# Tokens as the stationary operand in the last stages of a two-layer hybrid encoder, with a fold of two half sums

## The chip, the cores and the metric

One Trainium2 chip, all 8 of its cores, one program on each. Each core computes 64 of the 512 output tokens and reads every weight itself; there is no traffic between cores. The metric is the device time in microseconds of the slowest core.

## The reference

Two layers, each with a feed-forward block, a mixer and a second feed-forward block, around a residual stream of width 1024. The inner width of the feed-forward blocks is 2816. All is float32.

```python
for i in range(DEPTH):                                    # DEPTH = 2
    h_res = h_res + 0.5 * swiglu(rms_norm(h_res, ffn1_norm[i]), ffn1_w_in[i], ffn1_w_out[i])
    h = rms_norm(h_res, mix_norm[i])
    proj = h @ w_in[i]                                    # conv GLU in | q | k | v | gate logits
    y_a = conv_module(proj[..., :o_conv], conv_w[i], conv_b[i], conv_ln_g[i],
                      conv_ln_b[i], conv_w_out[i])        # GLU, depthwise conv of 31, LayerNorm, silu, matmul
    q = rms_norm(proj[..., o_conv:o_q].reshape(B, L, N_Q_HEADS, HEAD_DIM), q_norm[i])
    ...
    y_b = window_sink_attention(q, k, v, attn_sinks[i]) @ attn_w_out[i]
    gates = jax.nn.sigmoid(proj[..., o_v:] + gate_bias[i])
    merged = gates[..., :D_MODEL] * y_a + gates[..., D_MODEL:] * y_b
    h_res = h_res + merged @ w_out[i]
    h_res = h_res + 0.5 * swiglu(rms_norm(h_res, ffn2_norm[i]), ffn2_w_in[i], ffn2_w_out[i])
return h_res[:, N_META:]
```

## The kernel before

Features lie on the 128 partitions, tokens in the free dimension. A core holds 208 tokens: two chunks of 64 before its own (the window reaches back that far), its own 64, and 16 meta tokens. Each stage needs fewer of them than the stage before; from layer 1's mixer on most products are made for the 64 own tokens alone, its conv input for 94, its keys and values for 144.

The work of TensorE is a list, UNITS, made by list_units. A unit is one weight load of 16 blocks of 128x128 (1024 KB, 8 KB for each partition) or, for the feed-forward output, of 11 blocks (704 KB), and the products with it. Kinds and their order: `in` (22 units of a feed-forward block, gate and up columns side by side), `out` (8 tiles in two parts), and in a mixer `glu`, `k`, `q`, `v`, `gate`, `att`, `conv`, `merge` in the order of MIXER. Stages are numbered 0 to 3 for the four feed-forward blocks (LAST = 3) and 0, 1 for the two mixers. Every engine walks through this list in order, each with its own instructions for a unit, and the order of work on every engine is written out there; semaphores tie them together: `w_in` (weights landed), `used` (TensorE is done with a unit's weights), `taken` (its sums were read out of PSUM, so the bank is free).

SyncE issues all weight loads in the order of the list into a ring of slots, 10 at first, later 18; a load waits until the unit that had the slot before is done (L463 to L469). The sums of a unit go to one of three banks of `po` in turn (in the plain feed-forward stages to six banks, with `pscore` and `ptr`); a unit waits for the `taken` of the unit that used its bank.

`products` (L853 is its matmul) makes a unit's products with a weight block stationary and the tokens streaming. For the kinds in NARROW, those with few tokens, it takes each 128x128 block as two halves of 64 columns one after the other, which write to partitions 0 to 63 and 64 to 127. In the value unit (`token_values`, L925) it is the other way about: tokens are stationary and 256 weight columns stream.

VectorE then takes the sums out of PSUM: `in` multiplies by the inverse norm into `gu` (L1275), ScalarE makes silu (L635), GpSimd the product into the inner tile (L537); `q` and `gate` go through `empty` (L1151), `att` and `conv` into the gates (L1352, L1356), `merge` and `out` into the residual (L1361, L1300). After the last gate unit come, in this order: the mean over the convolved channels (GpSimd's sums, L499, then a product with ones on TensorE, L937), VectorE's centring (L1231), ScalarE's squares (L734), the variance likewise after the second `att` unit, the scaling (L1238) and ScalarE's silu (L741), for which the first `conv` unit waits. During q, v and gate units ScalarE also scales taps of the convolution (L723), which GpSimd adds up (L512); VectorE works on other taps (L1179).

Of the kernel before, what the change touches and what calls it, by code (L numbers as in the profile page):

```python
# [35 lines left out]
P = 128  # L36
# [46 lines left out]
NARROW |= {(kind, 2 * DEPTH - 1) for kind in ("in", "out")}  # L83
# [18 lines left out]
CONV_AFTER, MEAN_AFTER, VAR_AFTER = ("gate", KD - 1), ("gate", KD - 1), ("att", 1)  # L102
TAPS_PER_STEP = {"glu": 10, "k": 10, "q": 8, "v": 10, "gate": 10}
# [12 lines left out]
def list_units():  # L116
# [25 lines left out]
PLAIN_IN, PLAIN_OUT = (1, 2, 3), (1, 2, 3)  # L142
SPLIT_UNITS = [u for u, w in enumerate(UNITS) if (w.kind == "in" and w.at not in PLAIN_IN)
# [32 lines left out]
for _u, _w in enumerate(UNITS):  # L176
    GROUP_OF[_u] = _n
    _n += not (_w.kind == "out" and _w.part == 0)


def list_banks():

    banks, before, last, turn = {}, {}, [-1] * WIDE_BANKS, 0
    for u, w in enumerate(UNITS):
        if w.kind == "in":
# [37 lines left out]
def build(nc, x, norm_gains, params, qk_gain, sinks, key_mask, token_mask, full, halves_w, out):  # L223
    ctx = ExitStack()
    with ctx:
# [25 lines left out]
        kmask = sb("kmask", [P, 2, KEYS])  # L251
# [38 lines left out]
        def mixer_buffers(l, at):  # L290
# [5 lines left out]
                      ("qsq", [P, NKV, wm, 2]), ("y", [P, KD, wm]))  # L296
            return MixerBuffers(*(sb(f"{name}{l}", shape, at=at) for name, shape in shapes))
# [3 lines left out]
        wide.close()  # L301
        mb.append(mixer_buffers(1, ctx))
        more_wts[3:3] = [sb(f"slot_m{n}", [P, BLOCKS, P]) for n in range(3)] + [slot_x]
# [22 lines left out]
        low_done, gu_done = sem("low_done"), sem("gu_done")  # L326
# [39 lines left out]

        def results(u, w, tiles=2):

            return bank(u, w, tiles)
# [72 lines left out]
        def _(sp):  # L442
# [27 lines left out]
            for q in range(KD // 2):  # L470
                sp.wait_ge(taken, GROUP_OF[UNIT_OF["out", LAST, 2 * q + 1, 1]] + 1)
# [6 lines left out]
        def _(pool):  # L478
# [62 lines left out]
            for u, w in enumerate(UNITS):  # L541
                kind, at, i = w.kind, w.at, w.i
                if kind == "in":
# [4 lines left out]
                elif kind == "out":  # L548
                    if i == 0 and w.part == 0 and at not in PLAIN_IN:
                        gated(at, KF - 1)  # L550
                    if w.part and at < LAST:
                        n = next_norm(kind, at)
                        add_square(("norm", n), i, width(NORM_COLS[n]))
                elif kind == "merge":
# [15 lines left out]
        def _(act):  # L570
# [15 lines left out]
            def inner_hi(s, t):  # L586
# [4 lines left out]
                func(hw[:, t, 0:n], hf[:, t % 2, 0:n], ACT.Copy).then_inc(hh_done, 1)  # L591

# [168 lines left out]
            for u, w in enumerate(UNITS):  # L761
# [3 lines left out]
                if kind == "in" and at in PLAIN_IN:  # L765
# [17 lines left out]
                elif kind == "out":  # L783
# [4 lines left out]
                    if at == LAST:  # L788
                        continue
# [8 lines left out]
                elif kind == "k":  # L798
                    key_squares(at)
                elif kind == "q":  # L800
                    query_squares(at, i)
                if (kind, i) == KEY_SUMS_AFTER:
                    key_root(at)
                if kind == "merge":
                    n = next_norm(kind, at)
                    act.wait_ge(taken, GROUP_OF[u] + 1)
                    for m in (2 * i, 2 * i + 1):
                        operand_hi(n, m)
                        squares(n, m)
# [14 lines left out]
                if kind == "gate":  # L824
# [19 lines left out]
        def _(pe):  # L844
            mm = nc.tensor.matmul

            def products(u, dst, blocks, operand, begin=True, last=True, before=None):
# [7 lines left out]
                return ins  # L855

# [192 lines left out]
            for u, w in enumerate(UNITS):  # L1049
                kind, at, i = w.kind, w.at, w.i  # L1050
                if kind in ("in", "out"):
                    (wide_unit if u in SPLIT_OF else plain_unit)(u, w)
                    continue
                pe.wait_ge(taken, GROUP_BEFORE[u] + 1)
                pe.wait_ge(w_in[SLOT_OF[u]], 16 * USE_OF[u])
# [4 lines left out]
                if (kind, i) == ("glu", 0):  # L1060
# [7 lines left out]
                if kind == "v":  # L1068
# [6 lines left out]
                if (kind, i) == ("glu", 0):  # L1075
# [12 lines left out]
                if (kind, i) == VAR_AFTER:  # L1088
                    stat(("var", at), CONV_W[at])


        @block.vector
        def _(dve):
# [145 lines left out]

            for h in range(2):  # L1240
# [17 lines left out]
            ts(nsink[:, :], sink[:, :], -1.0, None, ALU.mult).then_inc(par_done, 1)  # L1258
            for a in (0, HD):
                nc.vector.tensor_copy(mask16[a:a + 1, :, :], kmask[a:a + 1]).then_inc(mask_done, 1)  # L1260
                nc.vector.memset(pick16[a:a + 1, :], 1.0).then_inc(mask_done, 1)
            dve.wait_ge(par_done, 3)

            for u, w in enumerate(UNITS):
# [3 lines left out]
                if kind == "in" and at in PLAIN_IN:  # L1268
# [207 lines left out]
```

## Time and profile before

| | us |
|---|---|
| median of three runs | 825.01 (823.39 to 825.95) |
| profiled execution | 830.72 |
| its span, core 7, the slowest | 829.2 |
| TensorE busy in the span | 773.4 (93%) |
| weights read by a core | 210.92 MB, 255 GB/s over the span |

The spans of the eight cores go from 817.6 to 829.2 us. The page shows core 7. A matmul of fp32 operands stands in the profile as two records, each with a weight load (PEld). A wait "issue" is one for which the profile shows no semaphore. The granted clock is a share of TensorE's full 2.4 GHz: 1.00 is that level, 0.5 the lower one of 1.2 GHz, and a mean over a stretch lies between.

### The profile page before, as it was taken

The numbers are of one execution on the slowest core, as the hardware profiler recorded it, in microseconds if no ns is written. First come the engines' busy times: TensorE is split into PE (matmuls) and PEld (weight loads), VectorE is DVE, ScalarE is ACT, GpSimd is POOL, SyncE is SP. The second block draws the span as 40 slices with busy tenths as digits, with TensorE's granted clock in tenths as the row PEclk, the third lists the DMA queues.
The fourth block names the chain that finished last, engine by engine and source line by source line (L and its number), as shares of the span: only waits on it lengthen the run. The fifth ranks groups of instructions, "written<-read, shape, count | busy, mean of one in ns | idle before, by whom it ended". The sixth has DMA issues, their size and how long they took to land.

```text
span 829.2 us, 23339 instructions; the slowest of 8 cores (817.6 to 829.2 us)
## 1 busy us (share of the span) xinstructions
PE 773.4 (93%) x8832; PEld 750.6 (91%) x8832; DVE 314.8 (38%) x799; ACT 293.3 (35%) x744; POOL 186.3 (22%) x411
## 2 busy tenths in 40 slices
PE   4999999999999989999999999999998898668888
PEld 4999999999988889999999999999997677668878
DVE  4888877633846943211111111111116364211100
ACT  5656655424677853020000020000026685111100
POOL 4111111212666660111110011110004445011110
PEclk9999999999999999999999999999999887877889
DMA  8999446989845457998558999667999979988850
GB/s 246 335 343 318 158 160 199 305 272 300 241 149 195 154 181 267 303 340 301 179 179 277 334 345 301 189 192 241 324 342 339 342 249 296 324 267 292 277 205 17
DMA packets 34497, 213.05 MB, mean 257 GB/s; under 512 B 5330, under 2 KB 5588, under 8 KB 14548
## 3 DMA queue, kind: packets, MB, share of 16 engines
q1 hardware_dynamic: 34068, 211.20, 77.2%
q8 instruction: 72, 1.18, 0.6%
q10 hardware_dynamic: 320, 0.36, 0.1%
q14 instruction: 37, 0.30, 0.1%
HBM read 210.92 MB, written 0.26 MB: 255 GB/s over the span
## 4 chain that ended last, share of the span: by engine, by line
PE 85%; issue 7%; DVE 3%; ACT 2%; POOL 1%; DMA 1%; ACTq 0%; SPq 0%; DVEq 0%; POOLq 0%
PE po L853 42%; PE pscore L853 13%; PE ptr L853 7%; PE po L879 6%; PE pscore L879 4%; PE po L881 3%; PE pscore L881 2%; PE ptr L879 2%; PE po L925 2%; POOL acc L499 1%; ACT tapped L723 1%; PE ptr L881 1%; DMA resid<-in_x 1%; DVE pstat L1179 1%; PE pstat L937 1%
## 5 line engine op out<-in xcount | busy, mean ns | idle before, releaser
L512 POOL TENSOR_TENSOR cv<-cv,tapped 128x174 f32<-128x174 f32 (+1 forms) x240 | 98.3, 446 | 94.3 <-ACT tapped L723 94.1
L635 ACT ACTIVATE sg<-gu 128x144 f32<-128x144 f32 (+2 forms) x88 | 27.9, 320 | 191.4 <-DVE gu L1275 191.3
L853 PE MATMUL po<-xg,wts 128*128 128x144 f32 (+2 forms) x608 | 84.7, 300 | 0.0
L853 PE MATMUL po<-xc,wts 128*64 128x64 f32 (+2 forms) x1344 | 77.7, 249 | 6.8 <-issue 6.8
L1107 DVE TENSOR_TENSOR wlo<-wts,whi 128x2048 fp32r<-128x2048 f32 (+1 forms) x37 | 74.1, 2004 | 24.2 <-ACT whi L579 24.0
L853 PEld LDWEIGHTS po<-xg,wts 128*128 128x128 f32 x608 | 82.3, 190 | 0.8
L853 PEld LDWEIGHTS po<-xc,wts 128*64 128x64 f32 (+1 forms) x1344 | 75.5, 158 | 8.3 <-issue 7.9
L723 ACT ACTIVATE tapped<-ub,prm 128x174 f32<-128x174 f32 (+1 forms) x240 | 78.8, 387 | 5.2 <-POOL cv L512 2.0
L579 ACT ACTIVATE whi<-wts 128x2048 fp32r<-128x2048 f32 (+1 forms) x37 | 62.5, 1688 | 25.6 <-PE po L881 11.5
L602 ACT ACTIVATE sq<-resid 128x144 f32<-128x144 f32 (+2 forms) x48 | 14.3, 323 | 149.8 <-DVE resid L1361 58.6
L853 PE MATMUL pscore<-xc,wts 128*128 128x144 f32 (+1 forms) x608 | 56.1, 274 | 6.3 <-issue 6.2
L1179 DVE SCALAR_TENSOR_TENSOR pstat<-ub,prm,pstat 128x174 f32<-128x174 f32 (+1 forms) x232 | 61.3, 340 | 0.3 <-issue 0.2
L853 PEld LDWEIGHTS pscore<-xc,wts 128*128 128x128 f32 (+1 forms) x608 | 54.5, 181 | 6.7 <-issue 6.7
L879 PE MATMUL po<-xw,whi 128*128 128x416 f32 x184 | 58.3, 378 | 1.7 <-DVE wlo L1116 1.7
L537 POOL TENSOR_TENSOR hp<-sg,gu 128x144 f32<-128x144 f32 x44 | 21.4, 489 | 150.8 <-ACT sg L635 150.8
L499 POOL TENSOR_TENSOR acc<-acc,sq 128x144 f32<-128x144 f32 (+3 forms) x48 | 31.2, 649 | 106.4 <-ACT sq L602 103.0
L881 PE MATMUL po<-xw,wlo 128*128 128x208 f32 x184 | 48.5, 264 | 0.0
L853 PE MATMUL po<-xc,slot_m 128*64 128x64 f32 (+2 forms) x768 | 41.2, 252 | 5.7 <-issue 5.7
L1275 DVE TENSOR_TENSOR gu<-po,rms 128x288 f32<-128x288 f32 (+1 forms) x30 | 12.1, 402 | 89.5 <-PE po L853 89.5
L853 PEld LDWEIGHTS po<-xc,slot_m 128*64 128x64 f32 (+1 forms) x768 | 40.0, 159 | 6.3 <-issue 6.3
L879 PEld LDWEIGHTS po<-xw,whi 128*128 128x128 f32 x184 | 35.7, 194 | 2.4 <-issue 2.2
L537 POOL TENSOR_TENSOR hf<-sg,gu 128x208 f32<-128x208 f32 x22 | 15.7, 715 | 92.1 <-ACT sg L635 92.1
(239 smaller groups left out, 1437.2 us busy)
## 6 DMA issues: line engine op xcount, KB each, us to landing
wts<-in_full SPq DMA_DIRECT2D x106, 1024.0 KB, 10.4
wts<-in_halves_w SPq DMA_DIRECT2D x44, 704.0 KB, 4.9
slot_h<-in_full SPq DMA_DIRECT2D x28, 1024.0 KB, 7.8
slot_m<-in_full SPq DMA_DIRECT2D x16, 1024.0 KB, 10.2
slot_h<-in_halves_w SPq DMA_DIRECT2D x9, 704.0 KB, 5.1
slot_m<-in_halves_w SPq DMA_DIRECT2D x8, 704.0 KB, 5.7
slot_x<-in_full SPq DMA_DIRECT2D x5, 1024.0 KB, 11.2
slot_x<-in_halves_w SPq DMA_DIRECT2D x3, 704.0 KB, 4.2
```

The costliest lines, as they stand in the source:

```text
L499: tt(acc[:, 0:w], first if m == 1 else acc[:, 0:w], tile, ALU.add).then_inc(acc_done, 1)
L512: tt(mb[l].cv[:, j, 0:w], mb[l].cv[:, j, 0:w], mb[l].tapped[:, n % TAPPED, 0:w], ALU.add).then_inc(tap_added, 1)
L537: tt(dst, sg[:, n % 2, 0:w], gu[:, n % 2, 1, 0:w], ALU.mult).then_inc(h_done, 1)
L579: func(whi[:, s % SPLIT_SLOTS, 0:w.blocks, :], weights(u)[:, 0:w.blocks, :], ACT.Copy).then_inc(hi_done, 1)
L635: func(sg[:, n % 2, 0:w], gu[:, n % 2, 0, 0:w], ACT.Silu).then_inc(silu_done, 1)
L723: func(mb[l].tapped[:, n % TAPPED, 0:w], src, ACT.Identity, scale=scale).then_inc(tap_scaled, 1)
L853: ins = mm(dst[f, :], weights(u)[:, b, f], operand(k), start=begin and n == 0, stop=last and n == len(blocks) - 1, skip_group_check=True)
L879: mm(dst[:, 0:2 * c], whi[:, s, b, :], operand[:, k, 0:2 * c], start=begin, stop=False, skip_group_check=True)
L881: ins = mm(dst[:, 0:c], wlo[:, s, b, :], operand[:, k, 0:c], start=False, stop=last, skip_group_check=True)
L925: ins = mm(b[r, at:at + n], normed(3 * l + 1, k, slice(a, z)), wt[:, k, :], start=k == 0, stop=k == KD - 1, skip_group_check=True)
L1107: tt(wlo[:, s, 0:n, :], weights(u)[:, 0:n, :], whi[:, s, 0:n, :].bitcast(F32), ALU.subtract)\
L1179: tap_step[j] = step(stt(partial, src, scale, partial, ALU.mult, ALU.add))
```

## The change

In layer 1's mixer (queries 0 to 2, all gates, all attention outputs, conv outputs 0 to 2, merge 0 to 2) and in the last feed-forward block, tokens become the stationary operand and weights stream. A unit in the list BY_TOKEN (43 of them) multiplies, for each of the 8 feature tiles k, the 128x64 tokens with 256 weight columns; even k goes to partitions 0 to 63, odd k to 64 to 127 of the same 256 columns of a bank. ScalarE copies these sums to SBUF (`ev`, two slots), and TensorE multiplies them with `fold`, two identities of 64 one above the other: that adds the two halves and turns the result back to features on partitions. The folded tile lies in the next 128 columns of the same bank, and VectorE takes it from there.

TensorE issues the fold of a unit behind the next unit's products; VectorE's step (`take`) and what ScalarE and GpSimd do with its result come one or two units later in their lists. The 16 `out` units of the last block become 11 units `last` of 1024 KB, each with two inner tiles against all 1024 output columns; the sums of all 11 stay in the banks `ptr` and `pov`, and at the end four copies, folds and residual steps follow, then the four output transfers. `y` of layer 1 shares its memory with the convolved tiles, and layer 1's silu after the convolution moves from the second to the third `att` unit in ScalarE's list. The weights' layout in DRAM follows. Layer 0 and the third feed-forward block keep their work; `take` holds the steps that stood in VectorE's loop.

```diff
-NARROW |= {(kind, 2 * DEPTH - 1) for kind in ("in", "out")}
+SILU_AFTER = (1, 2)
     def feed_forward(s):
         for t in range(KF):
             add("in", s, t)
+        if s == LAST:
+            for i in range(KF // 2):
+                add("last", s, i)
+            return
...
+BY_TOKEN = [u for u, w in enumerate(UNITS) if (w.kind, w.at) in (("in", LAST), ("gate", DEPTH - 1), ("att", DEPTH - 1))
+            or (w.kind in ("q", "conv", "merge") and w.at == DEPTH - 1 and w.i < KD // 2 - 1)]
...
+        def row_sums(u):
+            return po[:, GROUP_OF[u] % BANKS, 0:2 * P]
+        def folded_at(o):
+            return po[:, o % BANKS, 2 * P:3 * P]
...
@@ SyncE, the end
-                sp.wait_ge(taken, GROUP_OF[UNIT_OF["out", LAST, 2 * q + 1, 1]] + 1)
+                sp.wait_ge(taken, group("last", LAST, 0) + q + 1)
@@ GpSimd
-                if kind == "in":
+                if at == LAST and kind in ("in", "last"):
+                    if 2 <= u - LAST0 <= KF + 1:
+                        gated(at, u - LAST0 - 2)
+                elif kind == "in":
@@ ScalarE
+                if u in TOKEN_OF:
+                    n = TOKEN_OF[u]
+                    act.wait_ge(used, u + 1)
+                    if n >= 2:
+                        act.wait_ge(folded, n - 1)
+                    token_sums(n % 2, row_sums(u))
+                if at == LAST and kind in ("in", "last"):
+                    t = u - LAST0
+                    if t == 0:
+                        root(("norm", norm_of(w)), width(STAGE_COLS[at]))
+                    if 2 <= t <= KF + 1:
+                        silu(at, t - 2)
+                    if u + 1 == len(UNITS):
+                        act.wait_ge(used, u + 1)
+                        act.wait_ge(folded, len(BY_TOKEN))
+                        for q in range(KD // 2):
+                            token_sums(q, (ptr, pov)[q // 2][:, q % 2 * 2 * P:(q % 2 + 1) * 2 * P])
...
-                if kind == "gate":
+                if u - 1 in TOKEN_OF and UNITS[u - 1].kind == "gate":
+                    gate_tanh(at, UNITS[u - 1].i)
+                if kind == "gate" and u not in TOKEN_OF:
                     gate_tanh(at, i)
...
                     root(("var", at), CONV_W[at])
                     func(bait[:, 2 * at + 1:2 * at + 2], eps1[:, :], ACT.Silu)
+                if kind == "att" and i == SILU_AFTER[at]:
                     conv_silu(at)
@@ TensorE
+            def by_token(dst, operand, k, wt, begin, last):
+                r = HALVES[k % 2]
+                return mm(dst[r, :], operand, wt, start=begin, stop=last, skip_group_check=True)
+            def fold_sums(n, slot, o):
+                pe.wait_ge(par_done, 4)
+                pe.wait_ge(ev_done, n + 1)
+                if n >= len(BY_TOKEN):
+                    pe.wait_ge(taken, o - BANKS + 1)
+                src = (ev if slot < 2 else late_ev)[:, slot % 2, :]
+                for t in range(2):
+                    ins = mm(folded_at(o)[:, t * CHUNK:(t + 1) * CHUNK], src[:, t * P:(t + 1) * P], fold[:, :],
+                             start=True, stop=True)
+                ins.then_inc(folded, 1)
+            def token_unit(u, operand, before):
+                pe.wait_ge(w_in[SLOT_OF[u]], 16 * USE_OF[u])
+                pe.wait_ge(taken, GROUP_BEFORE[u] + 1)
+                for k in range(KD):
+                    if before:
+                        before(k)
+                    wt = weights(u)[:, 2 * k:2 * k + 2, :].rearrange("p t n -> p (t n)")
+                    ins = by_token(row_sums(u), operand(k), k, wt, k < 2, k >= KD - 2)
+                return ins
+            def last_unit(u, w):
+                i = w.i
+                pe.wait_ge(w_in[SLOT_OF[u]], 16 * USE_OF[u])
+                if i == 0:
+                    pe.wait_ge(o_done, len(BATCHES[0]) + len(BATCHES[1]))
+                for half in range(2):
+                    for k in (2 * i, 2 * i + 1):
+                        pe.wait_ge(h_done, LAST * KF + k + 1)
+                        b = k % 2 * KD + half * KD // 2
+                        wt = weights(u)[:, b:b + KD // 2, :].rearrange("p m n -> p (m n)")
+                        ins = by_token((ptr, pov)[half], inner_tile(LAST, k), k, wt, k < 2, k >= KF - 2)
+                ins.then_inc(used, 1)
+                fold_unit(u - 1)
+                if u + 1 == len(UNITS):
+                    for q in range(KD // 2):
+                        fold_sums(len(BY_TOKEN) + q, q, GROUP_OF[u] + q)
...
                 if (kind, i) == VAR_AFTER:
                     stat(("var", at), CONV_W[at])
+                fold_unit(u - 1)
@@ VectorE
+                if u - 1 in TOKEN_OF:
+                    take(u - 1)
+                if at == LAST and kind in ("in", "last"):
+                    if u == LAST0:
                         inverse(("norm", norm_of(w)), width(STAGE_COLS[at]))
+                    if u + 1 == len(UNITS):
+                        for q in range(KD // 2):
+                            dve.wait_ge(folded, len(BY_TOKEN) + q + 1)
+                            r = resid[:, 2 * q:2 * q + 2, cols(MINE)]
+                            sums = folded_at(GROUP_OF[u] + q).rearrange("p (t n) -> p t n", t=2)
+                            stt(r, sums, 0.5, r, ALU.mult, ALU.add).then_inc(taken, 1)
```

## Rows read from the trace of the kernel before

**Rows 1.** Cores: span, mean granted TensorE clock.

```profile
core 3: 821.4 us, clock 0.985
...
core 7: 829.2 us, clock 0.951
```

**Rows 2.** Waits of TensorE, core 7, 600 to 829 us: total, times, longest.

```profile
PE po L853 <- issue: 25.1, 15, 3.4
PE pscore L853 <- issue: 8.6, 4, 3.1
...
PE ptr L853 <- issue: 1.5, 1, 1.5
```

**Rows 3.** Timeline, TensorE of core 7: start, length, what, records, idle before.

```profile
640.37 3.94 PE L853 MATMUL po<-xc,wts 128*64 128x64 f32 x126 [2.67 <-issue]
647.66 0.89 PE L853 MATMUL po<-xc,wts 128*64 128x64 f32 x18 [3.34 <-issue]
```

**Rows 4.** The page, parts 1 and 3: busy time and instructions; packets, MB.

```profile
PE 773.4 (93%) x8832; PEld 750.6 (91%) x8832; DVE 314.8 (38%) x799; ACT 293.3 (35%) x744; POOL 186.3 (22%) x411
...
q8 instruction: 72, 1.18, 0.6%
```

**Rows 5.** DMA queues of core 7, 712.5 to 715.6 us: packets, MB, share.

```profile
q1 hardware_dynamic: 124, 0.89, 98.0%
q8 instruction: 1, 0.02, 2.2%
```

**Rows 6.** Timeline, TensorE of core 7, three runs of narrow products.

```profile
614.15 3.93 PE L853 MATMUL po<-xc,slot_m 128*64 128x94 f32 x91
...
768.67 6.57 PE L853 MATMUL po<-xc,wts 128*64 128x64 f32 x190
...
810.28 5.24 PE L853 MATMUL pscore<-hs,wts 128*64 128x64 f32 x174
```

**Rows 7.** Chain that ended last, core 2: start, length, line, records.

```profile
642.34 3.46 PE po L925 x16
645.79 1.00 PE pov L963 x8
...
694.73 0.36 PE pstat L937 x2
```

**Rows 8.** Groups of ScalarE, core 7, 636 to 712 us: busy, mean ns.

```profile
L659 ACT ACTIVATE ptb<-ptr 80x256 f32<-80x256 f32 x4 | 1.5, 379 | 0.0
...
L836 ACT ACT_TABLE_LOAD x1 | 1.3, 1283 | 0.0
```

**Rows 9.** Timeline, GpSimd's sums for the mean, core 3, then core 7.

```profile
692.57 2.62 POOL L499 TENSOR_TENSOR acc<-acc,cv 128x64 f32<-128x64 f32 x6
...
692.30 2.62 POOL L499 TENSOR_TENSOR acc<-acc,cv 128x64 f32<-128x64 f32 x6
```

**Rows 10.** Timeline, SyncE of core 7: the last weight load.

```profile
797.85 0.33 SPq L469 DMA_DIRECT2D slot_h<-in_halves_w  x1
```

**Rows 11.** Core 7 by stretch: length, busy time by engine, clock, DMA, GB/s.

```profile
697.50:737.50 40.00, 29.73 (x775) 28.68 (x777) 8.77 (x39) 9.34 (x29) 3.84 (x12) 0.79 0.94 298
737.50:802.00 64.50, 52.81 (x1419) 51.85 (x1417) 7.39 (x25) 8.57 (x26) 7.33 (x23) 0.76 0.87 285
...
770.00:780.00 10.00, 8.88 (x266) 8.79 (x264) 1.17 (x4) 1.03 (x4) 1.46 (x5) 0.81 0.90 288
...
802.00:826.80 24.80, 22.28 (x705) 21.53 (x701) 1.86 (x8) 0.26 (x1) 0.32 (x1) 0.99 0.07 18
```

**Rows 12.** Core 3 by stretch, the same columns.

```profile
696.60:734.30 37.70, 28.06 (x776) 27.16 (x775) 8.68 (x39) 9.28 (x29) 3.83 (x12) 0.91 0.95 311
734.30:796.50 62.20, 45.88 (x1419) 44.70 (x1415) 7.29 (x25) 8.59 (x26) 7.32 (x23) 0.97 0.89 299
796.50:819.10 22.60, 22.03 (x710) 21.48 (x704) 1.87 (x8) 0.26 (x1) 0.32 (x1) 1.00 0.06 14
```

**Rows 13.** DMA issues, core 7, 560 to 830 us: KB each, us to landing.

```profile
out<-resid SPq DMA_DIRECT2D x4, 64.0 KB, 1.7
```

More of the change, by code:

```diff
@@ L177 @@
     GROUP_OF[_u] = _n
-    _n += not (_w.kind == "out" and _w.part == 0)
+    _n += not (_w.kind == "last" or _w.kind == "out" and _w.part == 0)
 def list_banks():
@@ L184, in list_banks @@
     for u, w in enumerate(UNITS):
-        if w.kind == "in":
+        if w.kind == "last":
+            continue
+        if w.kind == "in" and w.at < LAST:
             if w.i == 0 and w.at % 2:
@@ L591, in inner_hi, with token_sums, merged @@
                 func(hw[:, t, 0:n], hf[:, t % 2, 0:n], ACT.Copy).then_inc(hh_done, 1)
+            def token_sums(slot, src):
+                func((ev if slot < 2 else late_ev)[:, slot % 2, :], src, ACT.Copy).then_inc(ev_done, 1)
+            def merged(u):
+                n = next_norm("merge", UNITS[u].at)
+                act.wait_ge(taken, GROUP_OF[u] + 1)
+                for m in (2 * UNITS[u].i, 2 * UNITS[u].i + 1):
+                    operand_hi(n, m)
+                    squares(n, m)
             def operand_hi(n, m):
@@ L799, in _ @@
                     key_squares(at)
-                elif kind == "q":
+                elif kind == "q" and u not in TOKEN_OF:
                     query_squares(at, i)
+                if u - 1 in TOKEN_OF and UNITS[u - 1].kind == "q":
+                    query_squares(at, i - 1)
                 if (kind, i) == KEY_SUMS_AFTER:
                     key_root(at)
[L804 to L809, printed above, removed]
+                if u - 1 in TOKEN_OF and UNITS[u - 1].kind == "merge":
+                    merged(u - 1)
+                if kind == "merge" and u not in TOKEN_OF:
+                    merged(u)
                 if (kind, i) == KEYS_AFTER:
@@ L1050, in _ @@
                 kind, at, i = w.kind, w.at, w.i
-                if kind in ("in", "out"):
+                if kind == "last":
+                    last_unit(u, w)
+                    continue
+                if kind in ("in", "out") and u not in TOKEN_OF:
                     (wide_unit if u in SPLIT_OF else plain_unit)(u, w)
                     continue
-                pe.wait_ge(taken, GROUP_BEFORE[u] + 1)
-                pe.wait_ge(w_in[SLOT_OF[u]], 16 * USE_OF[u])
+                if u not in TOKEN_OF:
+                    pe.wait_ge(taken, GROUP_BEFORE[u] + 1)
+                    pe.wait_ge(w_in[SLOT_OF[u]], 16 * USE_OF[u])
                 c, before = operand_cols(w), None
@@ L1398, in pair, with by_row @@
         return np.concatenate([block(name, l, 0, KD, c) for c in (c0, c1)], axis=1)
+    def by_row(name, l, c0, c1):
+        return np.stack([block(name, l, 0, KD, c) for c in (c0, c1)], axis=2).reshape(P, BLOCKS, P)
     full, halves = [], []
-    for w in UNITS:
-        l, i = (w.at // 2 if w.kind in ("in", "out") else w.at), w.i
+    for u, w in enumerate(UNITS):
+        l, i = (w.at // 2 if w.kind in ("in", "out", "last") else w.at), w.i
         ffn = f"ffn{w.at % 2 + 1}"
-        if w.kind == "in":
+        if w.kind == "in" and w.at == LAST:
+            full.append(by_row(f"{ffn}_w_in", l, i * P, FF + i * P))
+        elif w.kind == "last":
+            full.append(np.concatenate([block(f"{ffn}_w_out", l, 2 * i + k, 1, m * P) for k in range(2)
+                                        for m in range(KD)], axis=1))
+        elif w.kind == "in":
             full.append(pair(f"{ffn}_w_in", l, i * P, FF + i * P))
```

124 lines of the change are left out of this document (72 added, 52 removed).

## The prediction

> **What bounds the kernel now.** Read the cores first [rows 1]: the profiled execution took 830.72 us, 829.2 of it the span of core 7, with 1.5 around it; the median of the three runs shown is 825.01, 5.7 under it. Core 7 ran at a mean granted clock of 0.951, core 3 at 0.985 and 821.4 us. So two cores are worked out below, one held and one not. The change touches only what runs from about 634 us on, where layer 1 works on 64 tokens.
>
> There TensorE is the long pole, but not by arithmetic. On core 7 it stood still for 25.1 + 8.6 + 1.5 = 35.2 us after 600 us, all under "issue", that is, with no semaphore to blame [rows 2]. The timeline gives the pattern: 126 product records, then a stop of 3.34 us [rows 3]. A record is one matmul instruction, an fp32 product is two records, and each has its weight load, so 126 to 128 records are some 256 instructions. The page counts 72 instruction packets for 2 x 8832 such instructions, 245 per packet, and the stretch that ends with one stop (712.5 to 715.6) holds exactly one packet of them, while weights fill 98% of the DMA engines [rows 4, 5]. My reading: TensorE runs out of instructions, and the next 16 KB wait behind weights. A narrow unit is 64 records, so a packet lasts two units; with its stop that is 7.3 us (640.37 to 647.66) [rows 3].
>
> Weights themselves are not late: the last load is issued at 797.85 [rows 10], and the last products end at 826.8 [rows 11].
>
> **A token unit.** Before, 16 weight blocks in two halves of 64 columns, 64 tokens streaming: 64 records. At full clock these take 5.24 / 174 = 30.1 ns each, 1.93 us a unit; at a granted clock of 0.81 (770 to 780 [rows 11]) 6.57 / 190 = 34.6 ns, 2.2 us [rows 6]. After, 8 token tiles stationary, 256 weight columns streaming: 16 records, the same columns in all.
>
> Their price is bounded by two rows. Unpaired, the value unit shows it: 16 records of 256 columns with tokens stationary, all on one half of the array, take 3.46 us, 216 ns each [rows 7]. Paired, two halves stream at once: records of 94 columns took 3.93 / 91 = 43 ns on alternate halves [rows 6], where 216 x 94/256 = 79 ns would be the unpaired price; so alternation halves it already. The new order alternates the halves too, and a second half already overlaps with a product on other data (block k of one half beside k+1 of the other). I take the paired price, 108 ns, plus half a pair at the start: 16 x 0.108 + 0.11 = **1.83 us**, 2.25 at 0.81. Bounds 1.73 and 3.46.
>
> **A fold** is new: two fp32 products, four records, stationary 128x128, 64 columns. The statistics product is of that form, in the same surroundings: two records 0.36 us at full clock. Eight records of 128x128 with two columns take 1.00 us, 0.125 each [rows 7]. So a fold is 0.36 + 2 x 0.125 = **0.61 us**, 0.75 at 0.81. From below, products alone: 4 x 0.06 = 0.24; from above, twice the pair: 0.72. I take the row of its own form.
>
> The two 0.36 us records cost 0.11 more than 2 x 0.125, as if the array were emptied once when it leaves the half tiles. The Trainium skill says that a change of tiling mode drains the engine (TensorEngine Tiling (Array Packing), Key Properties). If the way back drained it as well, 43 folds would add 5 us to the sum below; the rows show no such second gap.
>
> So a token unit is 2.44 us (3.0 at 0.81) against 1.93 (2.2) **plus its share of the stops**. It issues 40 instructions, six units to a packet, 14.6 us, twice the 7.3 us that a packet now needs: I expect no stops among token units. There are 43: queries 3, gates 8, attention out 4, conv out 3, merge 3, feed-forward in 22.
>
> **What hides the rest.** ScalarE copies 128x256 sums for each unit. The nearest row is 0.38 us [rows 8]; it lies beside the 1.83 us of the next unit, because the fold of a unit is issued behind the next unit's products. If ScalarE came late, the whole copy (0.4 us and two hand-overs) would be on TensorE's path. VectorE's step moves one unit later and waits for the fold; three banks still cover it: bank reuse asks for the step of three units before. GpSimd's product moves two units later, nobody waits. The last weights are 11 loads of 1024 KB for 16 of 704 KB, the same bytes; SP's order does not change, except that all four output transfers now wait for the end.
>
> **The sum, stretch by stretch** [rows 11, 12], core 3 first, the held core 7 behind it.
> - Queries: 6 us of stops end there [rows 3], 3 folds and the copies come in; glu units keep 128 instructions each, so some stops stay: between -4.4 and +1.6, taken -2 (-2).
> - Gates up to the mean: here ScalarE and GpSimd's taps set the pace. GpSimd's sums for the mean end at 692.57 + 2.62 = 695.2 on core 3, and the mean starts at 696.6, where the next stretch begins [rows 9, 12]. Eight copies put 3.0 us on that chain: 698.2, +1.6 (core 7: 692.3 + 2.6 + 3.0 = 697.9, +0.5). The stops vanish, but what is late next is this chain.
> - Mean to the end of merge: five units and five folds up to the first conv unit with two statistics, 9.2 + 3.1 + 1 = 13.2. One tanh falls behind the square root and may need two more table loads (1.28 us each [rows 8]) on the way to the variance; I put 1.5 of these 2.6 on the path. The rest: five more token units (9.2), the two units that stay plain (3.9) and six folds (3.7), 16.7. Together 31.4 for 37.7: -6.3 (36.2 for 40.0: -3.8).
> - Feed-forward in: 1.83 + 1 for norm and statistics + 21 x 2.44 = 54.1 for 62.2: -8.1. Core 7: 2.25 + 1.1 + 21 x 3.0 = 66.4 for 64.5: +1.9.
> - Feed-forward out: 11 units of 8 records with 512 columns, 11 x 4 x 0.43 = 18.9, and a fold, 19.5 for 22.6: -3.1 (between -5 and -1, taken -3, by whether the clock comes back as it does now).
> - The end: before, one VectorE step and one transfer, 829.2 - 826.8 = 2.4 us behind the last product. After, four copies (1.5), a fold (0.6), a VectorE step (0.3), issue and transfer (0.4 + 1.7) [rows 8, 13], some 4.7: +2.3 (+2.3).
>
> Core 3: -15.6, 805.8 us, with 1.5 around it 807. Core 7: -4.1, 825.1, with 1.5 **827**. The gain is almost wholly the stops, and a core at full clock lost most by them.
>
> Weights: core 3 received 37.7 x 311 + 62.2 x 299 = 30.3 MB in the two middle stretches [rows 12], 93 us at 311/0.95 = 327 GB/s. These stretches shrink to 85 us. The flow then reaches 8 us into the last 19.5; the slack is thin and I add 1 us. **Forecast: 808 us**, for all cores at full clock in the end stages.
>
> **Rivals.**
> (a) *The clock is held.* Core 7 had 0.79 and 0.76 in the two stretches, core 3 0.91 and 0.97 at the same work [rows 11, 12]. The stops hid that: a held core stops less. Without stops the clock counts fully, and a held core ends at 827 against the median of 825, inside what a measurement tells apart. For: one pair of cores did it in the profile. Against: the three runs lie 5 us under the profiled one. Chance 0.18.
> The Trainium skill tells of a current limit that takes a die to 13/16 of the clock (TensorE: Matmul & The Clock Gate, Seeing it yourself) and says to budget 1.95 GHz for sustained all-core matmuls. By it every core would go as core 7, 827 us. The trace agrees for core 7 (0.76 to 0.81) and not for core 3.
> (b) *Long streams don't pair.* If two halves overlap only with short streams, a record costs 216 ns: +1.63 us in each of 43 units, 70 us, and 11 x 1.72 = 19 in the last stage: **896 us, slower**. It turns from gain to loss at about 130 ns a record (17 us over 776 records). Against: pairing is as good at 94 columns as at 64. Chance 0.06.
> (c) *Folds wait for ScalarE.* 47 x 0.45 us, 829 us. The place would be feed-forward in; it decides if a copy comes later than 1.8 us behind its unit. ScalarE was 8.6 of 62.2 us busy there [rows 12]. Chance 0.08.
> (d) *The change doesn't end the stops*, since something other than instruction delivery causes them: half of core 3's 26 us of idle TensorE in the three stretches (length less busy time [rows 12]) stays, 821 us. Chance 0.08.
>
> **How the numbers follow.** Forecast 0.60, (a) 0.18, (b) 0.06, (c) 0.08, (d) 0.08. A measurement of this kernel tells about 0.3%, 2.5 us, from no change. Faster: 0.60, and 0.35 of (a), 0.3 of (c), 0.7 of (d): 0.74. Slower: (b), 0.25 of (a), 0.45 of (c), 0.1 of (d): 0.15. The rest, 0.11, is no change. The range goes from 797 (folds at 0.4 us) to 829, which takes in (a), (c), (d) and leaves out (b).
>
> **What would show it.** Token units ending 2.4 us apart in feed-forward in, 16 records some 107 ns apart at full clock; no "issue" stops there; folds of 0.6 us that wait for nothing; the mean some 1 us later; 4.7 us behind the last product. A unit of 4 us would be (b), idle before the folds with ScalarE as releaser (c), a granted clock of 0.81 on the slowest core (a). The prediction is wrong if the folds cost over 1 us or if weights become what TensorE waits for.

## The result, and the profile after

The changed kernel takes 813.18 us (median of four runs, 813.04 to 815.52) where the kernel before, on the same chip, takes 824.26 (823.39 to 825.95): 0.987 of the time, with a 95% interval of 0.9844 to 0.9895. It is faster by 1.3%. The forecast was 808, with a range of 797 to 829: 17 us less than the 825.01 it started from, of which 11 came. One of the four executions of e5 below (872.01 us), in which the cores of one die ran at a lower clock, is left out of its numbers; with it the median of e5 is 810.14, from which the expectation of e10 has its 3.0 us.

The profiled execution took 813.14 us. First the cores, span and mean granted clock; core 3 is the one that the prediction worked out at full clock, core 5 the slowest.

```profile
core 3: 808.3 us, clock 0.987
...
core 5: 811.3 us, clock 0.984
```

No core is held: the eight means lie between 0.984 and 0.991, where two of [rows 1] stood at 0.985 and 0.951. Then the waits of TensorE on core 3, from 600 us on: total, times, longest.

```profile
PE po L927 <- ACT ev L623: 5.8, 2, 5.0
...
PE pstat L1045 <- POOL acc L524: 2.7, 2, 2.1
PE po L910 <- issue: 0.8, 1, 0.8
```

The 35.2 us under "issue" of [rows 2], core 7, were 39.2 on core 3 and are down to 0.8 there. On top stands something new: folds (L927) that wait for ScalarE's copies (L623). The page of core 5 (busy time and instructions; packets, MB):

```profile
PE 778.1 (96%) x6340; PEld 706.7 (87%) x6340; DVE 314.1 (39%) x796; ACT 310.0 (38%) x793; POOL 188.9 (23%) x411
...
q8 instruction: 53, 0.87, 0.4%
```

2 x 6340 instructions came in 53 packets, 239 each, against 245 in [rows 4]. The stretches of core 3: length, busy time by engine, granted clock, DMA share, GB/s. They are gates to mean, mean to merge, feed-forward in and out, and at the end two pieces of the queries, the stretch that the forecast got wrong.

```profile
663.80:695.30 31.50, 25.77 (x211) 15.95 (x209) 18.99 (x88) 25.69 (x100) 19.01 (x64) 0.95 0.78 247
695.30:727.40 32.10, 32.10 (x337) 22.39 (x338) 8.07 (x37) 15.35 (x41) 3.19 (x10) 0.95 1.00 335
727.40:782.50 55.10, 54.51 (x439) 34.60 (x439) 7.71 (x27) 14.70 (x47) 7.38 (x23) 1.00 1.00 340
782.50:802.90 20.40, 20.40 (x98) 7.16 (x96) 0.58 (x2) 1.04 (x4) 0.96 (x3) 1.00 0.16 66
```

```profile
608.00:647.20 39.20, 33.41 (x548) 28.78 (x547) 19.25 (x76) 22.95 (x71) 13.71 (x47) 0.91 1.00 347
639.40:645.00 5.60, 5.60 (x24) 3.54 (x24) 1.86 (x9) 3.75 (x15) 3.64 (x13) 0.50 1.02 364
```

Against [rows 12], TensorE is now idle 0.6 us in feed-forward in where it was idle 62.2 - 45.9 = 16.3. It has more to do there (54.5 busy for 45.9), and still the stretch is 7 us shorter. The DMA engines are now busy all through the stretches from the mean to the end of feed-forward in (1.00, where [rows 12] has 0.95 and 0.89).

| core 3, us | before | forecast | after |
|---|---|---|---|
| queries (end of the feed-forward block before, to the last query product) | 36.1 | -2 | 39.2, +3.1 |
| v, glu 6 and 7 | 17.6 | not named | 16.6, -1.0 |
| gates up to the mean | 33.3 | +1.6 | 31.5, -1.8 |
| mean to the end of merge | 37.9 | -6.3 | 32.1, -5.8 |
| feed-forward in | 62.2 | -8.1 | 55.2, -7.0 |
| feed-forward out | 22.4 | -3.1 | 20.4, -2.0 |
| behind the last product | 2.4 | +2.3 | 5.4, +3.0 |

Core 3 came to the queries at 608.0 us, where it was 609.5 before, so 1.5 of its 13.1 us come ahead of all that was changed. Its stretches are not those of every core: before, the gates took 30.4 to 33.3 us on the eight cores, 31.5 on the mean, and core 3 was the longest; after, they take 29.8 to 31.5, 31.1 on the mean.

A token unit in feed-forward in, timeline of TensorE on core 5 (start, length, records):

```profile
736.79 1.95 PE L917 MATMUL po<-wts,xc 128*64 128x256 f32 x16
738.67 0.66 PE L927 MATMUL po<-fold,ev 128*128 128x64 f32 x4
739.26 1.95 PE L917 MATMUL po<-slot_m,xc 128*64 128x256 f32 x16
```

A period is 739.26 - 736.79 = 2.47 us, 1.88 for the products and 0.59 for the fold. And the queries on core 3, TensorE first, then ScalarE:

```profile
630.74 3.62 PE L917 MATMUL po<-wts,xc 128*64 128x256 f32 x32
639.39 1.09 PE L927 MATMUL po<-fold,ev 128*128 128x64 f32 x4 [5.03 <-ACT ev L623]
640.41 3.68 PE L917 MATMUL po<-wts,xc 128*64 128x256 f32 x16
```

```profile
635.25 1.28 ACT L736 ACT_TABLE_LOAD   x1 [3.00 <-DVE glu L1266]
...
636.84 2.14 ACT L762 ACTIVATE tapped<-ub,prm 128x64 f32<-128x64 f32 x8
638.88 0.36 ACT L623 ACTIVATE ev<-po 128x256 f32<-128x256 f32 x1
```

The sums of the first query unit were ready with the first half of the 32 records, some 632.6. ScalarE copied them at 638.88: in its list of work the copy stands behind glu unit 5's tanh, which waits 3.00 us for VectorE (busy with the key norm) and then loads a table, and behind eight taps. TensorE stood for 5.03 us, and then ran 5.6 us at a granted clock of 0.50, the lower of its two levels: the next 16 records took 3.68 us for 1.95. The wait and the clock together cost 5.0 + 2.8 = 7.8 us.

### The profile page after: what moved, and what is told of

The parts are those of the page before. It is cut to its first block, busy times and chain, and to the rows that moved or that the text cites. A ratio compares the mean times of both kernels' runs of the same rounds, so it can differ in the third digit from the quotient of the medians.

```text
span 811.3 us, 18558 instructions; the slowest of 8 cores (805.2 to 811.3 us)
## 1 busy us (share of the span) xinstructions
PE 778.1 (96%) x6340; PEld 706.7 (87%) x6340; DVE 314.1 (39%) x796; ACT 310.0 (38%) x793; POOL 188.9 (23%) x411
## 4 chain that ended last, share of the span: by engine, by line
PE 81%; DVE 5%; issue 5%; ACT 4%; POOL 2%; DMA 1%; ACTq 0%; DVEq 0%; SPq 0%; POOLq 0%
PE po L910 30%; PE pscore L910 10%; PE po L917 8%; PE po L987 6%; PE ptr L910 5%; PE pscore L987 4%; PE po L927 3%; PE po L989 3%; ACT tapped L762 2%; PE pscore L989 2%; PE ptr L987 2%; POOL acc L524 2%; DVE pstat L1294 2%; PE ptr L917 1%; PE pov L917 1%
## 5 line engine op out<-in xcount | busy, mean ns | idle before, releaser
L1367 DVE TENSOR_TENSOR gu<-po,rms 128x128 f32<-128x128 f32 (+1 forms) x42 | 15.6, 371 | 114.8 <-PE po L910 68.9
L987 PE MATMUL po<-xw,whi 128*128 128x416 f32 x184 | 56.2, 366 | 2.8 <-DVE wlo L1231 2.8
L910 PE MATMUL po<-xc,wts 128*128 128x144 f32 (+2 forms) x576 | 50.9, 267 | 0.0
L910 PEld LDWEIGHTS po<-xc,wts 128*128 128x128 f32 (+1 forms) x576 | 49.8, 168 | 0.6
L910 PE MATMUL pscore<-xc,wts 128*128 128x144 f32 x352 | 44.4, 286 | 0.0
L927 PEld LDWEIGHTS po<-fold,ev 128*128 128x128 f32 x180 | 24.9, 201 | 21.9 <-issue 21.7
L910 PEld LDWEIGHTS pscore<-xc,wts 128*128 128x128 f32 x352 | 43.7, 190 | 0.0
L917 PE MATMUL po<-wts,xc 128*64 128x256 f32 x304 | 40.4, 409 | 0.0
L562 POOL TENSOR_TENSOR hf<-sg,gu 128x208 f32<-128x208 f32 x22 | 17.9, 812 | 88.4 <-ACT sg L674 88.4
```

The lines of the kernel that those rows point to most:

```text
L562: tt(dst, sg[:, n % 2, 0:w], gu[:, n % 2, 1, 0:w], ALU.mult).then_inc(h_done, 1)
L910: ins = mm(dst[f, :], weights(u)[:, b, f], operand(k), start=begin and n == 0, stop=last and n == len(blocks) - 1, skip_group_check=True)
L917: return mm(dst[r, :], operand, wt, start=begin, stop=last, skip_group_check=True)
L927: ins = mm(folded_at(o)[:, t * CHUNK:(t + 1) * CHUNK], src[:, t * P:(t + 1) * P], fold[:, :], start=True, stop=True)
L987: mm(dst[:, 0:2 * c], whi[:, s, b, :], operand[:, k, 0:2 * c], start=begin, stop=False, skip_group_check=True)
```

## Experiments

The theory: what the change gains is the stops, in which TensorE has no instructions, and what it pays are the folds, each with its whole length where TensorE is never idle, and one fold that waits for ScalarE's copy in the queries. Rivals: the new products are cheaper in themselves; the stops have another cause than instruction packets behind weights; the taps of ScalarE and GpSimd set the mean, so that nothing ahead of it counts. e1, e2, e3, e7 and e8 are one execution each, the others four; on their chips the kernel before took 823.95 to 825.34 us, so their times stand beside the 813.18 of the change as they are.

**The old number of instructions in the new order**, e1:

```diff
-                for k in range(KD):
+                for n in range(0, 2 * P, 64):
+                  for k in range(KD):
...
-                    ins = by_token(row_sums(u), operand(k), k, wt, k < 2, k >= KD - 2)
+                    ins = by_token(row_sums(u)[:, n:n + 64], operand(k), k, wt[:, n:n + 64], k < 2, k >= KD - 2)
```

> The changed kernel, but each token unit's products cut into four pieces of 64 weight columns: 64 records again, the same columns streamed, some 136 instructions a unit in place of 40; folds, copies and the last stage stay. Theory (TensorE runs out of instructions): a packet of 245 holds under two units again, the stops under 'issue' come back among the 43 units as in the kernel before, feed-forward in goes from 55 us to 63 to 72 and the whole to 825 to 840 us. Rival (the gain is that longer streams are cheaper): only the products change, 64 x 30.1 = 1.93 us for 1.88, 43 x 0.05 = 2 us, 815 us, and no stops.

838.18 us. Feed-forward in takes 71.9 us on core 3, and the stops are back. TensorE's timeline, core 3:

```profile
755.69 0.22 PE L917 MATMUL po<-slot_m,xc 128*64 128x64 f32 x1 [1.93 <-issue]
...
761.49 0.57 PE L917 MATMUL po<-slot_x,xc 128*64 128x64 f32 x13 [0.67 <-issue]
...
767.02 0.92 PE L917 MATMUL po<-wts,xc 128*64 128x64 f32 x25 [0.46 <-issue]
```

From one stop to the next are 1 + 64 + 51 product records and 8 of folds, 124 in all; from 761.49 to 767.02 again 13 + 64 + 39 and 8, 124. In [rows 3] it was 126, in other units and another order. What repeats is the count of instructions, not a place in the program. The theory's 825 to 840 holds. Of the 16.7 us by which feed-forward in grew on core 3, 9.7 are stops under "issue". The 64 records of a unit take 2.01 us at full clock for 1.88, 2.9 us in 22 units; the other 4 us were not taken apart.

**A third way between**, e2: the same edit with 128 in place of 64.

> The changed kernel with each token unit's products cut into two pieces of 128 weight columns: 32 records, some 72 instructions a unit. Theory (stops come when a packet is used up faster than the next is brought, 7.3 us): 245 / 72 = 3.4 units of 2.47 us = 8.4 us to a packet, a little over 7.3, so few or no stops and 813 to 816 us. Rival (each instruction costs, whatever the packets): a third of what the cut into four costs.

812.11 us, feed-forward in 55.6, on core 3 one wait of 0.4 us under "issue", at a plain unit, 32 records in 1.97 us. So 72 instructions a unit cost nothing that shows, where 136 cost 25 us. That is not a price of each instruction. It fits stops that come when a packet is used up before the next is there: here one lasts some 8 us (8.4 worked out), and the next came after 5.5 us (e1, 761.49 to 767.02) to 7.3 [rows 3]. The rival falls.

**Less weight traffic under the kernel before**, e7:

```diff
-                src = (full if w.blocks == BLOCKS else halves_w)[w.source, :, :, :]
-                sp.dma_start(weights(u)[:, 0:w.blocks, :], src).then_inc(w_in[SLOT_OF[u]], 16)
+                n = 4 if w.at == LAST and w.kind in ("in", "out") else w.blocks
+                src = (full if w.blocks == BLOCKS else halves_w)[w.source, :, 0:n, :]
+                sp.dma_start(weights(u)[:, 0:n, :], src).then_inc(w_in[SLOT_OF[u]], 16)
```

> The kernel before, with the weight loads of the last feed-forward block cut to 4 of 16 (or 11) blocks: three quarters of that block's weights are left out, every instruction stays. Theory (instruction packets wait behind weights): with the weight queues nearly empty the stops in feed-forward in and out vanish, feed-forward in falls from 62 to 69 us to 22 x 1.93 + 1.8 + 1 = 45 us, out from 22 to 20, the whole from 824 to about 803. Rival (the stops have another cause): both stretches as before, 824 us.

793.6 us. Core 3, mean to merge and feed-forward in (length, busy, clock, DMA share, GB/s):

```profile
690.00:717.00 27.00, 23.14 (x616) 22.24 (x616) 7.12 (x34) 9.09 (x27) 5.24 (x18) 0.87 0.34 100
717.00:762.00 45.00, 43.87 (x1408) 42.98 (x1409) 8.56 (x31) 9.00 (x29) 7.95 (x25) 1.00 0.46 128
```

All instructions of the kernel before, 72 packets too, but the stops are gone where the weights are few: 45 us for 62.2. Loads run ahead, so the stretches before it were shorter too, mean to merge 29.1 us for 37.9 and the gates 29.7 for 33.3, which the expected 803 had left out. Feed-forward out took 21.7 us, not the expected 20. With e1, where the stops follow the count of instructions, this settles rival (d) against it. It also shows that the old order is the cheaper one for TensorE: 45 us without stops, against 55 with folds.

**Neighbours on the same half of the array**, e3:

```diff
-                    ins = by_token(row_sums(u), operand(k), k, wt, k < 2, k >= KD - 2)
+                    ins = by_token(row_sums(u), operand(k), k // 4, wt, k % 4 == 0, k % 4 == 3)
```

> The changed kernel, but a token unit's k tiles 0 to 3 all go to one half of the array and 4 to 7 to the other, so that neighbours no longer lie on different halves. Theory (alternation is what halves the price): a record costs 0.216 us as in the value unit, a unit 3.5 + 0.59 = 4.0 us in place of 2.47, feed-forward in 55 + 22 x 1.55 = 89 us, all 43 units +67 less what lies beside the taps of the gates, about 870 us. Rival (the price doesn't hang on the order): 813 us.

842.91 us, feed-forward in 74.4. TensorE, core 3: the first five records of a unit, and a whole one.

```profile
775.34 1.29 PE L917 MATMUL po<-wts,xc 128*64 128x256 f32 x5
```

```profile
775.34 2.86 PE L917 MATMUL po<-wts,xc 128*64 128x256 f32 x16
778.13 0.66 PE L927 MATMUL po<-fold,ev 128*128 128x64 f32 x4
```

On one half the records follow each other at 216 ns (a record alone lasts 0.43 us, the five 1.29, so four steps of 0.215), the price of [rows 7]. The unit takes 2.79 us and not 16 x 0.216 = 3.46, as at the change of half the two run side by side for about three records. So the order is what halves the price, though 30 us were lost and not 57: the expectation overlooked the overlap in the middle. The Trainium skill says that tiles work independently of one another (TensorEngine Tiling (Array Packing), Key Properties); the trace agrees, 108 ns a record in turn and 216 on one half.

**Folds issued twice**, e8:

```diff
-                for t in range(2):
+                for t in (0, 1, 0, 1) if n < len(BY_TOKEN) else (0, 1):
```

> The changed kernel with the two products of every unit's fold issued twice over, into the same place: 4 records more for each of the 43 token units, which the trace shows 0.11 us apart, 0.45 us a unit. Theory (folds lie wholly on TensorE's path where TensorE is never idle): feed-forward in from 55.2 to 55.2 + 22 x 0.45 = 65.1 us, mean to merge +4 for its ten, the queries at most +1, the gates +0 to +3.6 by how far the taps hide them, the whole 813 + 14 to 19 = 827 to 832. Rival (folds run beside the products of the next unit, and TensorE's time is set by weights or taps): under +3 us.

828.75 us, 15.6 more. Feed-forward in 64.6 for 55.2: 9.4 us for 22 units, 0.43 each. Mean to merge grew by 3.2, the queries by 0.7, out by 0.9, and the gates by 1.0 where 8 x 0.43 = 3.4 were issued.

```profile
753.94 1.10 PE L927 MATMUL po<-fold,ev 128*128 128x64 f32 x8
754.97 1.95 PE L917 MATMUL po<-wts,xc 128*64 128x256 f32 x16
756.85 1.10 PE L927 MATMUL po<-fold,ev 128*128 128x64 f32 x8
```

Nothing hides a fold in feed-forward in. In the gates most of it is hidden. The folds of feed-forward in cost 22 x 0.59 = 13 us of its 55.

**Queries, gates, and both, as before**, e4, e5 and e6:

```diff
-            or (w.kind in ("q", "conv", "merge") and w.at == DEPTH - 1 and w.i < KD // 2 - 1)]
+            or (w.kind in ("conv", "merge") and w.at == DEPTH - 1 and w.i < KD // 2 - 1)]
```

```diff
-BY_TOKEN = [u for u, w in enumerate(UNITS) if (w.kind, w.at) in (("in", LAST), ("gate", DEPTH - 1), ("att", DEPTH - 1))
+BY_TOKEN = [u for u, w in enumerate(UNITS) if (w.kind, w.at) in (("in", LAST), ("att", DEPTH - 1))
```

> The changed kernel with the three query units as in the kernel before. Theory P (the wait of 4.78 us of the first fold for ScalarE, and TensorE at a granted clock of 0.50 for 5.7 us behind it, push everything that follows): the queries go from 39.2 us to some 36.5, the whole 2 to 4 us down, 809 to 811. Theory M (the taps of ScalarE and GpSimd set the mean anyway): the mean starts where it does now, 812 to 814. Rival (queries by token pay as the others do): 3 units with stops of 3.3 us for each two, +3, 816.

> The changed kernel with the eight gate units as in the kernel before. The stops come back there (8 units, 4 stops of 3.3 us, 8 x 0.54 us less for folds: +9 us of TensorE), 8 copies of 0.38 us leave ScalarE. Theory M (taps set the mean): 3 us less on that chain, so -1 to +2 us, 812 to 815. Theory P (TensorE sets the pace): +9 less the 3.6 us idle there now, +4 to +6, 817 to 819.

> The changed kernel with both the queries and the gates as in the kernel before. If the two parts add: theory P -3 +5 = +2, 815; theory M -1, 812. If the queries alone set the rest, as the runs with one of them left out tell, 810.

| | median, us | to before, 95% interval |
|---|---|---|
| the change | 813.18 | 0.9844 to 0.9895 |
| e4, queries as before | 810.42 | 0.9795 to 0.9838 |
| e5, gates as before (three runs) | 809.5 | 0.9789 to 0.9835 |
| e6, both as before | 809.78 | 0.9779 to 0.9834 |

Each of the two parts loses time, so the change would have been better without either; together they give 3.4 us and not 2.8 + 3.7. The slowest of eight cores is a rough measure here: the mean span of the eight falls from 808.8 us to 805.6 (e4), 805.1 (e5) and 803.6 (e6), so 5.2 of 3.1 + 3.7. For the queries that is theory P, and their stretch is 36.9 us on core 3, 35.7 to 37.7 on all; the old stops return there. TensorE of e4, core 3:

```profile
639.84 5.50 PE L910 MATMUL po<-xc,wts 128*64 128x64 f32 x126 [3.22 <-issue]
646.54 0.80 PE L910 MATMUL po<-xc,wts 128*64 128x64 f32 x18 [1.20 <-issue]
```

For the gates neither theory had it: -1 at best was expected, and it is -3.7. On core 3 TensorE has 4.2 us of stops there again, and the mean starts 2.1 us sooner behind glu 7 all the same (29.31 for 31.45): the eight copies are off ScalarE, which is busy for 23.5 us there in place of 25.7, and TensorE's wait of 2.1 us for GpSimd's sums is gone. On the mean of the eight cores the gates are 1.1 us shorter (30.0 for 31.1).

Behind the mean 30.3 us pass on core 3 for 32.1. With gates by token the last gate's tanh (L744) falls between two square roots, so ScalarE loads two more tables on the way to the variance. ScalarE's timeline, core 3, first of the change, then of e5:

```profile
699.34 1.28 ACT L892 ACT_TABLE_LOAD   x1
...
701.12 1.28 ACT L744 ACT_TABLE_LOAD   x1
...
703.29 1.28 ACT L664 ACT_TABLE_LOAD   x1
...
704.92 1.28 ACT L895 ACT_TABLE_LOAD   x1
```

```profile
694.21 1.28 ACT L892 ACT_TABLE_LOAD   x1
...
697.06 1.28 ACT L895 ACT_TABLE_LOAD   x1
```

TensorE's timeline shows that the loads are not what the 1.8 us are. Again core 3, the change, then e5:

```profile
695.53 0.62 PE L927 MATMUL po<-fold,ev 128*128 128x64 f32 x4
696.08 3.42 PE L917 MATMUL po<-slot_x,ao 128*64 128x256 f32 x16
699.43 0.83 PE L927 MATMUL po<-fold,ev 128*128 128x64 f32 x4
...
707.81 2.29 PE L917 MATMUL po<-wts,cv 128*64 128x256 f32 x16
```

```profile
694.32 1.89 PE L917 MATMUL po<-wts,ao 128*64 128x256 f32 x16
...
701.88 1.95 PE L917 MATMUL po<-wts,cv 128*64 128x256 f32 x16
```

Two folds of gate units, 0.55 and 0.76 us up to the next product, stood behind the mean and are gone in e5. The first conv unit, which waits for ScalarE's silu, takes 1.95 us for 2.29: that is all that TensorE can have lost there by the loads. On core 5 of e5, with no extra loads either, the stretch takes 32.0 us, as TensorE runs the first 6.5 us behind the mean at a granted clock of 0.55.

**The copies of the queries earlier**, e9, with all units by token as in the change:

```diff
+            def copied_at(u):
+                q0 = BY_TOKEN[0]
+                return {q0 - 1: (q0, q0 + 1), q0: (q0 + 2,)}.get(u, (u,) if u in TOKEN_OF and u > q0 + 2 else ())
...
-                if u in TOKEN_OF:
+                for t in copied_at(u):
```

> The changed kernel with ScalarE's copies of the first two query sums issued ahead of the tanh of glu unit 5 and the third ahead of the taps of the query step, nothing else moved. Both theories: the fold of the first query no longer waits 4.78 us, the granted clock stays at 1.00, v starts some 7 us earlier. Theory P: the whole goes down by 5 to 7 us, 806 to 808. Theory M (ScalarE's and GpSimd's taps set the mean): the wait moves to the gates, the mean starts at most 2 us earlier, 811 to 813.

807.48 us (807.16 to 808.23), 0.9785 of before (0.9767 to 0.9803): faster than the change, by an interval that doesn't touch its. TensorE, core 3:

```profile
631.71 3.62 PE L922 MATMUL po<-wts,xc 128*64 128x256 f32 x32
635.27 0.66 PE L932 MATMUL po<-fold,ev 128*128 128x64 f32 x4
636.28 1.95 PE L922 MATMUL po<-wts,xc 128*64 128x256 f32 x16 [0.35 <-DVE glu L1271]
...
640.56 3.15 PE L915 MATMUL po<-xc,wts 128*64 128x64 f32 x64 [1.74 <-DVE qb L1271]
```

The fold of the first query follows its products at once and takes 0.66 us at full clock. What is late next is VectorE's step of a query, 1.74 us, with a smaller loss of clock behind it. The queries fall from 39.2 to 35.5 us on core 3 and from 39.3 to 33.0 on core 0, where v had been expected some 7 us earlier. The gates keep their length (30.0 to 31.5), so the whole queue moves forward: theory P, and theory M falls as the reason why the queries don't count.

**Early copies and plain gates together**, e10:

> The early copies of the queries together with gate units as in the kernel before. Alone these took 5.7 and 3.0 us off the changed kernel. Theory (they remove different things, the wait of the first query's fold on one side, eight copies on the chain to the mean and two table loads behind it on the other): they add up, 813.2 - 8.7 = 804.5, between 803 and 806. Rival (both gains are the same slack in front of the mean): 807, no better than the early copies alone.

807.11 us (805.39 to 808.40), 0.9799 of before (0.9772 to 0.9826): on the slowest core not to be told from e9. The mean span of the eight cores tells more: 801.4 us (799.9 to 802.3 in the four executions) for 803.3 in e9 (803.1 to 803.8). So the two gains add in part: 7.4 us from the change's 808.8, where they are 5.4 and 3.7 alone. In the profile the part behind the mean keeps its gain (29.9 to 31.1 us for 32.1), while the gates are no shorter than in e9 (29.6 to 32.2) and hold stops again. TensorE's waits, core 3, 640 to 725 us:

```profile
PE po L915 <- issue: 6.3, 3, 2.5
```

Why the stops cost more here than in e5 wasn't tried; that they then come in a stretch with less slack in front of the mean is only argued.

## Why the forecast came out as it did

**What bounds the kernel: right.** TensorE out of instructions, with the next packet behind weights. e1, e2 and e7 show it from three sides: more instructions bring the stops back at the same count, an intermediate number doesn't, less weight traffic takes them away.

**The token unit: right.** 1.83 + 0.61 = 2.44 us was worked out; 1.88 + 0.59 = 2.47 was measured, and e3 shows that alternation is what makes the price. The fold's one extra gap is there (0.59 less 4 x 0.11 is 0.15). The products behind it also take 0.16 us more than 16 x 0.1075, the price in the last units (eight records of 512 columns in 1.72 us); the sum had 0.11 there as half a pair. Whether that is such a start or a second gap, no run tells.

**The queries: this step failed.** -2 was taken, between -4.4 and +1.6, and it was +3.1. Rival (c), a fold that waits for ScalarE, had the mechanism, but "the place would be feed-forward in", judged by how little of that stretch ScalarE is busy. It isn't load that decides but what stands ahead of the copy in ScalarE's order: in the queries a tanh that waits for VectorE's key norm, a table load and eight taps. One wait of 5 us, and the clock behind it, cost 7.8 us. e9 takes the cause away and gets 5.7 us back, and the stretch then takes 33 to 35.6 us, about the forecast's 36.1 - 2.

**Gates up to the mean: this step failed too.** +1.6 was forecast and -1.8 measured on core 3. The sum put eight copies on ScalarE's chain and left the rest of the chain as it was. Before, in the same stretch of core 3:

```profile
663.30:696.60 33.30, 23.68 (x569) 20.64 (x569) 19.02 (x89) 24.02 (x93) 18.80 (x64) 0.95 0.83 277
```

ScalarE is busy 1.7 us more after (25.7 for 24.0) but idle 3.5 less (5.8 for 9.3): its waits for VectorE's gate sums, which come from TensorE, fall from 3.3 to 1.0. So the chain had held part of the stops, and they went with them. That the wait in the queries had let the taps get ahead is not borne out: in e9, without that wait, the gates take 30.6 us on the mean of the eight cores, no more than the change's 31.1. Part of the -1.8 is core 3 itself, whose gates were the longest before. From the start of the queries to the mean the change is 3.1 - 1.0 - 1.8 = +0.3, against -0.4 forecast: the two misses hide each other. That copies lengthen this chain was right: e5 takes the eight off, and ScalarE is busy 2.2 us less on core 3, where 3.0 had been put on it.

**Mean to merge, feed-forward in and out: right in kind,** each up to 1.1 us short (-5.8 for -6.3, -7.0 for -8.1, -2.0 for -3.1). The two extra table loads came as said, but they were mis-sized: at most 0.34 us of TensorE's path, where 1.5 was put. That the part up to the first conv unit still came out at 14.7 us (695.29 to 710.02), as summed (13.2 + 1.5), is luck: the unit behind the mean took 3.35 us for 1.88, at a granted clock of 0.55 after the wait of 2.1 us, and the sum had nothing for that. In feed-forward in, 21 x 0.03 us of a longer unit are 0.6 of the 1.1. In out, 11 units take 1.72 us each, 18.9 as worked out; most of the rest is two folds and not one.

**The end:** +3.0 for +2.3. The tail of core 5, TensorE, ScalarE, VectorE and SyncE:

```profile
804.92 1.03 PE L917 MATMUL pov<-slot_h,hs 128*64 128x512 f32 x4
806.75 1.08 PE L927 MATMUL po<-fold,ev 128*128 128x64 f32 x8 [0.80 <-ACT ev L623]
807.66 1.06 PE L927 MATMUL po<-fold,late_ev 128*128 128x64 f32 x8
```

```profile
806.66 0.67 ACT L623 ACTIVATE late_ev<-pov 128x256 f32<-128x256 f32 x2
```

```profile
808.83 0.29 DVE L1431 SCALAR_TENSOR_TENSOR resid<-po,resid 128x128 f32<-128x128 f32 x1 [0.15 <-PE po L927]
```

```profile
807.85 1.93 SPq L498 DMA_DIRECT2D out<-resid  x4
```

The terms written there add up to 4.5 us, not 4.7. From the end of the products (805.95) the first fold waits 0.8 us, where four copies were put at 1.5. Then four folds (0.45 each, 2.1 in all up to VectorE's last step) lie on the path, not one of 0.6; the other copies and VectorE's first three steps run beside them. That step and the last transfer take 2.5.

**The sum.** Core 3 was put at 805.8 us and took 808.3; without the 1.5 us ahead of the queries its gain is 11.6 us, where 15.6 were forecast. The forecast's 808 came from adding 1.5 around the span and 1 for weights. The slowest core was 3.0 us behind core 3, and had been so at the start of the queries (611.2 for 608.0): 808.3 + 3.0 + 1.8 = 813.1. That the slowest of eight is not the one worked out was left out of the sum, though the trace before had it: core 5, at 0.983, took 826.5 us for core 3's 821.4. The 1 us for weights wasn't needed, as TensorE waits for none.

**Rivals.** (a) no core was held; the Trainium skill's 13/16 of the clock (TensorE: Matmul & The Clock Gate, Seeing it yourself) isn't shown by this execution, whose feed-forward stretches have 1.00. (b) records pair. (c) is the miss above. (d) falls with e1 and e7.

## What to carry to other kernels

Where TensorE stops with no semaphore to blame and after the same number of records each time, count instructions against packets: under heavy weight traffic fewer, longer instructions pay even if they add arithmetic, and 72 a unit were as good here as 40. When a step is handed to another engine, look at what stands ahead of it in that engine's order, and what that waits for; a low busy share says nothing on it. Price such a change stage by stage: of the seven kinds of unit converted here, the queries lost by their place in ScalarE's order and the gates by what they added to a chain on ScalarE and by two folds that fell behind the mean.

## What the runs showed of the hardware that was not expected

- The old order without stops (e7) needs 45 us in feed-forward in, the new one 55.2: the cost of stops was 17 us of 62 there.
- A wait of 5.0 us was followed by 5.6 us at a granted clock of 0.50, so that it cost half as much again behind it; a wait of 2.09 us before the mean was followed by 3.3 us at 0.55 (core 3, 16 records in 3.42 us for 1.95).
- The packets hold 239 to 245 of TensorE's instructions in all kernels (e1: 2 x 8404 in 69 packets, 244).
